# A dilated-attention and RG-LRU block on eight cores: the band masks made by GpSimd selects in place of mask matmuls

**Profile.** The page is one execution under the profiler, slowest core; times in us unless marked ns, Lnnn a source line. Parts: engine busy times, 40 slices in busy tenths (PEclk is TensorE's granted clock), DMA queues, the critical chain, the costliest instruction groups (busy, mean ns, idle before and its releaser), DMA issues.

```text
span 1348.9 us, 24165 instructions; the slowest of 8 cores (1333.7 to 1348.9 us)
## 1 busy us (share of the span) xinstructions
PE 1149.0 (85%) x7984; PEld 576.1 (43%) x7984; DVE 879.3 (65%) x1125; ACT 545.6 (40%) x716; POOL 213.8 (16%) x243
## 2 busy tenths in 40 slices
PE   2799997899979999799728888888888599999982
PEld 0355744447535565356413333333333244444430
DVE  1456657675675846657265888988888434666676
ACT  1243242332433333333106888888889221111110
POOL 3232222241322312222000000000002100000001
PEclk9899999999998999899659999999999799999996
DMA  9981101111101101110001001000008920122122
GB/s 166 178 153 17 19 11 29 17 17 17 25 11 22 18 9 25 17 17 10 1 9 32 1 17 17 16 17 1 9 3 133 205 51 0 63 79 73 68 78 78
DMA packets 29751, 58.33 MB, mean 43 GB/s; under 512 B 2496, under 2 KB 10816, under 8 KB 29632
## 3 DMA queue, kind: packets, MB, share of 16 engines
q0 software_dynamic: 22000, 33.38, 16.1%
q1 hardware_dynamic: 7632, 23.41, 5.4%
HBM read 81.76 MB, written 8.39 MB: 67 GB/s over the span
## 4 chain that ended last, share of the span: by engine, by line
PE 65%; DVE 15%; issue 8%; DMA 5%; ACT 4%; POOL 1%; DVEq 1%; another core or an unknown queue 0%; POOLq 0%; ACTq 0%
PE pA L395 25%; PE pA L492 9%; DVE s_arena L782 4%; PE pSS L432 4%; DMA s_XT<-xT 3%; PE pX L395 3%; PE pY L622 2%; PE pSS L622 2%; PE pB L410 2%; PE pA L561 2%; DMA s_arena<-wlp 2%; PE pSS L435 2%; DVE s_arena L895 2%; PE pY L561 1%; PE pT L585 1%
## 5 line engine op out<-in xcount | busy, mean ns | idle before, releaser
L395 PE MATMUL pA<-s_XT,s_wbf 128*128 128x512 bf16 (+1 forms) x1472 | 357.0, 388 | 44.4 <-DMA s_XT<-xT 33.1
L395 PEld LDWEIGHTS pA<-s_XT,s_wbf 128*128 128x128 bf16 x1472 | 140.7, 100 | 228.2 <-issue 83.9
L1021 POOL TENSOR_TENSOR s_arena<-s_arena 128x512 f32<-128x512 bf16 (+1 forms) x120 | 141.7, 1180 | 390.0 <-ACT s_arena L679 368.8
L658 ACT ACTIVATE s_arena<-pSS 128x1024 bf16<-128x1024 f32 x96 | 98.2, 1023 | 150.1 <-PE pSS L445 149.7
L679 ACT ACTIVATE s_arena<-pA,s_cst 128x512 bf16<-128x512 f32 (+1 forms) x120 | 81.1, 676 | 175.7 <-PE pA L395 168.8
L765 DVE TENSOR_TENSOR s_arena<-s_arena 128x512 bf16<-128x512 f32 (+1 forms) x120 | 131.2, 1094 | 19.5 <-DVE s_arena L758 17.3
L492 PE MATMUL pA<-s_wbf,s_XT 128*128 128x128 bf16 x2208 | 142.8, 226 | 0.0
L758 DVE TENSOR_TENSOR s_arena<-pB,s_arena 128x512 f32<-128x512 f32 (+1 forms) x120 | 81.2, 676 | 93.3 <-PE pB L410 89.7
L492 PEld LDWEIGHTS pA<-s_wbf,s_XT 128*128 128x128 bf16 x2208 | 136.6, 127 | 11.2 <-issue 8.6
L395 PE MATMUL pA<-s_XT 128*128 128x512 bf16 x512 | 119.0, 386 | 5.9 <-ACT s_arena L724 5.9
L802 DVE TENSOR_TENSOR s_arena<-pA,s_arena 128x512 bf16<-128x512 f32 (+1 forms) x72 | 48.2, 669 | 85.3 <-PE pA L492 85.1
(11 more groups left out here) (134 smaller groups left out, 1657.8 us busy)
## 6 DMA issues: line engine op xcount, KB each, us to landing
s_wbf<-win POOLq DMA_DIRECT2D x56, 256.0 KB, 3.9
s_XT<-xT POOLq DMA_DIRECT2D x8, 1024.0 KB, 50.0
s_arena<-xres SPq DMA_DIRECT2D x16, 512.0 KB, 3.5
y<-s_arena SPq DMA_DIRECT2D x16, 512.0 KB, 2.6
s_arena<-tab SPq DMA_DIRECT2D x16, 256.0 KB, 9.0
s_XT<-win POOLq DMA_DIRECT2D x16, 256.0 KB, 14.5
s_arena<-wlp POOLq DMA_DIRECT2D x8, 256.0 KB, 15.1
s_arena<-wo POOLq DMA_DIRECT2D x8, 256.0 KB, 22.1
```

Of the source, the lines that this page charges most:

```text
L395: ins = pe.matmul(dst, lhsT=w[:, 128 * kc:128 * kc + 128], rhs=mov(kc), start=(kc == 0), stop=(kc == 7))
L658: act.activation(out=PP[step % 2], in_=pSS[:, 0:1024], func=AF.Exp, scale=0.125).then_inc(s_ex, 1)
L1021: pool.tensor_tensor(out=t1[rope % NT1][:, 0:cols], in0=kn[rope % NKN][:, 0:cols], in1=tabs[0 if half == "m" else 2][:, c0:c0 + cols], op= ...
```

**Starting point.**

| what | value |
|---|---|
| time, median of 3 runs | 1350.5 us (1349.69 to 1351.02) |
| profiled execution: its span, slowest core | 1348.9 us |
| spans of the 8 cores | 1333.7 to 1348.9 us |
| median of the cores, die 0 and die 1 | 1344.3 us, 1341.5 us |
| mean granted TensorE clock, die 0 and die 1 | 0.946, 0.945 |
| busy share: TensorE, VectorE, ScalarE, GpSimd | 85%, 65%, 40%, 16% |
| chain that ended last: TensorE, VectorE, issue, DMA, ScalarE, GpSimd | 65%, 15%, 8%, 5%, 4%, 1% |

**Computes.**

```python
proj = x @ w_in + b_in            # x: (4, 4096, 1024); q, k, v of 3 head groups, gates, LRU input
q, k = rope(q), rope(k)
for g, (window, dilation) in enumerate(((128, 1), (512, 4), (2048, 16))):
    # positions regrouped by residue mod dilation; blocks of 128 queries
    # against [previous block, current block] of keys
    dist = qi + 128 - ki          # qi in 0..127, ki in 0..255
    band = (dist >= 0) & (dist <= 128)
    valid = band & (not_first_block | (ki >= 128))
    s = where(valid, q @ k.T * 64 ** -0.5, -1e30)
    o_g, lse_g = softmax(s) @ v, logsumexp(s)
attn = sum_g softmax_g(lse)[g] * o_g          # times SiLU gate, projected
# beside it: causal conv of 4 taps -> RG-LRU scan -> SiLU gate, projected
# merge by sigmoid gates, w_out, residual, LayerNorm
```

**Patch.** The mask matmuls are left out, and the first score matmul opens the bank. After the exponential, GpSimd sets the probabilities outside the band to zero by two `affine_select` operations for each step, one over the four previous-block tiles and one over the four current-block tiles (512 columns each, bf16). The weighted sums wait for them (`s_mk`) and no longer for the exponential (`s_ex`). Where the halo is absent, the halo's k bias and v bias are multiplied by the flag 0, so that its values are zero, and its column of ones for the sums is the flag. `NP` is a name for the number of probability buffers, still 2. On GpSimd a step's selects stand behind the rotary product of the slot at whose end the step's scores stand, by the same `points(u)` as on the other engines.

```diff
-D_HBIN, D_HBR, D_HBI, D_HSC, D_SC1, D_FBU, D_TMP, NCST2 = 0, 72, 80, 88, 96, 104, 112, 128
-B_ID, B_PM, B_ONES, B_MASK, NCB = 0, 128, 256, 320, 1344
+D_HBIN, D_HBR, D_HBI, D_HSC, D_SC1, D_FBU, D_TMP, D_FBK, NCST2 = 0, 72, 80, 88, 96, 104, 112, 128, 140
+B_ID, B_PM, B_ONES, B_HONES, NCB = 0, 128, 256, 320, 384
...
@@ -155,7 +155,8 @@
         KT = [cv.bf16(4096) for _ in range(2)]
         QT = [cv.bf16(2048) for _ in range(2)]
         VT = [cv.bf16(4096) for _ in range(2)]
-        PP = [cv.bf16(1024) for _ in range(2)]
+        NP = 2
+        PP = [cv.bf16(1024) for _ in range(NP)]
         NKN, NT1 = 3, 2
         kn = [cv.bf16(512) for _ in range(NKN)]
         t1 = [cv.f32(512) for _ in range(NT1)]
...
                 step = 8 * u + c
-                first = p0 < d
                 off = 2048 // d
                 kcol = lambda hh, s, m: by_residue(KT[u % 2], d, s, off + m, off + m + 128)[64 * hh:64 * hh + 64]
                 qcol = lambda hh, s, m, cnt: by_residue(QT[u % 2], d, s, m, m + cnt)[64 * hh:64 * hh + 64]
                 if step:
                     pe.wait_ge(s_ex, step)
-                for hh in range(2):
-                    pe.matmul(pS[hh], lhsT=ident, rhs=mask((0 if d == 16 else 256) if first else 512), start=True, stop=False)
                 pe.wait_ge(s_rope, ROPES[u])
                 for hh in range(2):
-                    pe.matmul(pS[hh][:, 0:128], lhsT=kcol(hh, s0, m0 - 128), rhs=qcol(hh, s0, m0, 128), start=False, stop=False)
+                    pe.matmul(pS[hh][:, 0:128], lhsT=kcol(hh, s0, m0 - 128), rhs=qcol(hh, s0, m0, 128), start=True, stop=False,
+                              skip_group_check=True)
                 if s0 == s1:
                     for hh in range(2):
-                        pe.matmul(pS[hh][:, 128:384], lhsT=kcol(hh, s0, m0), rhs=qcol(hh, s0, m0, 256), start=False, stop=False)
+                        pe.matmul(pS[hh][:, 128:384], lhsT=kcol(hh, s0, m0), rhs=qcol(hh, s0, m0, 256), start=False, stop=False,
+                                  skip_group_check=True)
                 else:
                     for hh in range(2):
-                        pe.matmul(pS[hh][:, 128:256], lhsT=kcol(hh, s0, m0), rhs=qcol(hh, s0, m0, 128), start=False, stop=False)
+                        pe.matmul(pS[hh][:, 128:256], lhsT=kcol(hh, s0, m0), rhs=qcol(hh, s0, m0, 128), start=False, stop=False,
+                                  skip_group_check=True)
                     for hh in range(2):
-                        pe.matmul(pS[hh][:, 256:384], lhsT=kcol(hh, s1, m1 - 128), rhs=qcol(hh, s1, m1, 128), start=False, stop=False)
+                        pe.matmul(pS[hh][:, 256:384], lhsT=kcol(hh, s1, m1 - 128), rhs=qcol(hh, s1, m1, 128), start=False, stop=False,
+                                  skip_group_check=True)
                 for hh in range(2):
-                    ins = pe.matmul(pS[hh][:, 384:512], lhsT=kcol(hh, s1, m1), rhs=qcol(hh, s1, m1, 128), start=False, stop=True)
+                    ins = pe.matmul(pS[hh][:, 384:512], lhsT=kcol(hh, s1, m1), rhs=qcol(hh, s1, m1, 128), start=False, stop=True,
+                                    skip_group_check=True)
                 ins.then_inc(s_S, 1)
 
             def weighted(u, c):
                 d, ((s0, m0, p0, c0), (s1, m1, p1, c1)) = blocks(u, c)
                 step = 8 * u + c
-                bank, P2 = XY[step % 3], PP[step % 2]
+                bank, P2 = XY[step % 3], PP[step % NP]
                 pe.wait_ge(s_vk, VS[u])
-                pe.wait_ge(s_ex, step + 1)
+                pe.wait_ge(s_mk, step + 1)
                 if step >= 3:
                     pe.wait_ge(*done_acc(step - 3))
                 if s0 == s1:
@@ -460,7 +464,7 @@
                 for summed in range(2):
                     for i, (tile, lo, hi, at) in enumerate(parts):
                         for hh in range(2):
-                            lhs = ones64 if summed else VT[u % 2][:, 128 * tile + 64 * hh:128 * tile + 64 * hh + 64]
+                            lhs = (hones64 if tile < d else ones64) if summed else VT[u % 2][:, 128 * tile + 64 * hh:128 * tile + 64 * hh + 64]
                             to = 256 * summed + at
                             ins = pe.matmul(bank[64 * hh:64 * hh + 64, to:to + hi - lo], lhsT=lhs, rhs=P2[:, 512 * hh + lo:512 * hh + hi],
                                             start=(summed == 0 and i == 0), stop=(summed == 1 and i == len(parts) - 1),
@@ -653,9 +657,9 @@
             def exps(u, c):
                 step = 8 * u + c
                 act.wait_ge(s_S, step + 1)
-                if step >= 2:
-                    act.wait_ge(s_pv, step - 1)
-                act.activation(out=PP[step % 2], in_=pSS[:, 0:1024], func=AF.Exp, scale=0.125).then_inc(s_ex, 1)
+                if step >= NP:
+                    act.wait_ge(s_pv, step - NP + 1)
+                act.activation(out=PP[step % NP], in_=pSS[:, 0:1024], func=AF.Exp, scale=0.125).then_inc(s_ex, 1)
 
             for u in range(13):
                 at = points(u)
@@ -676,7 +680,8 @@
                             if rope >= NKN:
                                 act.wait_ge(s_t1, rope - NKN + 1)
                                 act.wait_ge(s_pm, rope - NKN + 1)
-                            act.activation(out=kn[rope % NKN][:, 0:cols], in_=src, func=AF.Identity, bias=col(C_BIN + c),
+                            bias = col2(D_FBK + c - 12) if half == "h" else col(C_BIN + c)
+                            act.activation(out=kn[rope % NKN][:, 0:cols], in_=src, func=AF.Identity, bias=bias,
                                            scale=1.0).then_inc(s_ev, 1)
                             rope += 1
                         n += 1
@@ -744,6 +749,7 @@
             dve.wait_ge(s_lam, 2)
             ts(D_HSC, D_HSC + 8, cst2[:, D_TMP + 8:D_TMP + 16], -4.0).then_inc(s_const, 1)
             ts(D_SC1, D_SC1 + 8, cst2[:, D_TMP + 8:D_TMP + 16], -8.0).then_inc(s_const, 1)
+            ts(D_FBK, D_FBK + 12, cst[:, C_BIN + 12:C_BIN + 24], col(C_FLAG)).then_inc(s_const, 1)
             dve.wait_ge(s_const, NCONST)
 
 
@@ -799,9 +805,10 @@
                                 dve.wait_ge(s_pv, 8 * (u - 1))
                             at_b = 128 * (4 * (u % 3) + u // 3)
                             bias = vb[:, at_b:at_b + 128].unsqueeze(1).to_broadcast([128, cols, 128])
-                            dve.tensor_tensor(out=VT[u % 2][:, 128 * half:128 * half + 128 * cols].rearrange("p (a c) -> p a c", c=128),
-                                              in0=pA[n % 2][:, 0:128 * cols].rearrange("p (a c) -> p a c", c=128), in1=bias,
-                                              op=ALU.add).then_inc(s_vk, 1)
+                            dve.scalar_tensor_tensor(out=VT[u % 2][:, 128 * half:128 * half + 128 * cols].rearrange("p (a c) -> p a c", c=128),
+                                                     in0=bias, scalar=col(C_FLAG) if half < DILS[u % 3] else 1.0,
+                                                     in1=pA[n % 2][:, 0:128 * cols].rearrange("p (a c) -> p a c", c=128),
+                                                     op0=ALU.mult, op1=ALU.add).then_inc(s_vk, 1)
                             vs += 1
                         elif kind == "s":
                             sl = slice(c0, c0 + 512)
@@ -1007,8 +1014,21 @@
 
             n = rope = ev = 0
             nextw = NW
+
+            def keep(u, c):
+
+                step = 8 * u + c
+                p = PP[step % NP].rearrange("p (b w t) -> p b w t", w=2, t=128)
+                pool.wait_ge(s_ex, step + 1)
+                pool.affine_select(out=p[:, :, 0, :], in_=p[:, :, 0, :], pattern=[[0, 4], [-1, 128]], base=0, channel_multiplier=1,
+                                   compare_op=ALU.is_ge, fill=0.0)
+                pool.affine_select(out=p[:, :, 1, :], in_=p[:, :, 1, :], pattern=[[0, 4], [1, 128]], base=0, channel_multiplier=-1,
+                                   compare_op=ALU.is_ge, fill=0.0).then_inc(s_mk, 1)
+
             for u in range(12):
-                for kind, k, half, c0, cols in SLOTS[u]:
+                at = points(u)
+                for i in range(len(SLOTS[u])):
+                    kind, k, half, c0, cols = SLOTS[u][i]
                     while nextw < 44 and (WDONE[nextw - NW][1] <= n - 1 if WDONE[nextw - NW][0] is s_pj else False):
                         load_w(nextw)
                         nextw += 1
@@ -1022,6 +1042,11 @@
                                            in1=tabs[0 if half == "m" else 2][:, c0:c0 + cols], op=ALU.mult).then_inc(s_t1, 1)
                         rope += 1
                     n += 1
+                    for k in at[i]:
+                        if k < 8:
+                            keep(u - 1, k)
+            for k in range(8):
+                keep(11, k)
 
 
             for s_, v_ in ATT_END:
@@ -1098,13 +1123,7 @@
         pm[partner, m] = 1.0
     cb[:, B_PM:B_PM + 128] = pm
     cb[:, B_ONES:B_ONES + 64] = 1.0
```

(15 more changed lines are left out.)

**Effect.** Faster: a run takes 1.6% less time than it did.

The changed kernel takes 1328.1 us, median of 4 runs (1326.77 to 1330.92). Against the kernel before on the same chip its time is 0.9836 of it, 95% interval 0.9821 to 0.9850: about 22 us less. Some executions of a kernel run in a slower state, with a lower granted clock on one die: the medians here count every run, the ratios and their intervals leave those out, so the two can differ by 2 or 3 us. The profiled execution spans 1325.7 us, its cores 1311.6 to 1325.7 us.

What follows compares the result with a forecast made beforehand. The prediction took TensorE as the limit in the attention, busy 522.12 of 560 us. It summed 1350.5 - 36 (masks) + 10 (tail) + 12 (short gaps) + 5 (VectorE) = 1341.5 us and predicted 1341 us, between 1317 and 1377.

Steps and rivals of the forecast that it cites:

- What the mask matmuls are worth: In the attention on TensorE: removing two mask matmuls saves 0.54 us a step, 48 us over 88 steps, three quarters counted: 36 us.
- The length of a select: On GpSimd, between exponential and weighted sum: 1.0 to 1.1 us a select, estimated from the 1180 ns product; about 2.2 us a pair.
- The tail: Last unit's eight steps, no projections between: selects in series add 2.2 us, masks' removal saves 0.97; 8 x 1.3, about 10 us more.
- The short gaps: Steps one slot apart in units of 14 slots: selects make weighted sums late by 0.3 to some 1 us; 16 gaps, about 12 us.
- VectorE beside a busier GpSimd: GpSimd works 200 us more beside VectorE, whose operations may stretch; rotary products queue behind the selects: about 5 us.
- The other side: Select of 2 us: tail pays 25 us, 16 short gaps 40 us, time about 1370 us; slower by over 0.2%: 0.37.

**Why the prediction named the right side and too small a gain.**

The change took 22 us off 1350.6 us; about 9 us were forecast (to 1341 us). The main cause of the gain is the removed work on TensorE: with the mask matmuls gone and the selects left out too, the kernel took 1308.9 us, 42 us less than before, and the selects give 20 us of that back. The forecast failed in the length of the selects.

- **What the mask matmuls are worth.** The forecast counted 0.54 us in each of 88 steps, 48 us, and kept three quarters, 36 us, for the sake of other waits. The tail is the eight steps of the last unit, which have no projections between them. Without the selects, the stretch up to it became 648.2 - 613.6 = 34.6 us shorter. This term was right in size, though the quarter was an allowance that no row priced. On one core, TensorE's busy time fell by 41.7 us only, with a granted clock of 0.95 up to the tail and not 0.96, and its waits for VectorE grew by 6.4 us. With VectorE's reciprocals shortened in both kernels the busy time fell by 46.6 us at the same clock (0.99), and 11.8 us came back as waits for VectorE's rotary product, at the places where the sums are divided.
- **The length of a select.** The forecast took 1.0 to 1.1 us from the two-operand GpSimd product of 1180 ns, and 2.2 us for a pair. This is the step that failed, and it sized the terms for the tail and for the short gaps: a select took 0.63 us alone and 0.65 to 0.69 us in the mean, and a pair puts 1.35 us between the exponential and the weighted sum. The Trainium skill, GPSIMD Engine Reference, section 3.1, gives about 1.8 cycles an element as the best case of a tight loop, with 769 ns for 512 elements, and some 2.6 for a two-input `tensor_tensor`; by that page a select is estimated at 0.77 us and, at its 1.2 GHz, the product at 1.11 us. The trace has 0.63 us, below that best case, and about 1.18 us; the measured times decide. They agree that the product is much the longer, but one of its operands and its result are f32 where a select reads and writes bf16, and no run here parts the two causes.
- **The tail.** Forecast: 8 x 1.3, about 10 us more (2.2 less 0.97 us is 1.23, which also makes about 10). Measured: 3.3 us over seven of the eight steps (31.1 to 34.4 us). The mechanism, selects in series and masks gone, was right: a tail step takes 3.58 us with neither, 4.54 with masks, 4.93 with selects, 5.90 with both. With three selects in a step, near a pair's forecast length, the tail grew by 8.9 us.
- **The short gaps.** Sixteen gaps between steps hold only one projection. Forecast: the weighted sums late in all 16, 12 us. In the changed kernel 5 are late, by 5.2 us in all. With masks and selects both there are 16, but 13 of them are in short gaps and 3 in gaps of two slots, so that the number agrees in part by luck. In the changed kernel the twelve short gaps of the later units each follow a wait of 2.70 to 4.26 us for VectorE, and in eleven of them the projection in the gap is slowed enough to hide the selects: in one of them the granted clock is 0.50 and it takes 3.56 us instead of 2.02. In the one where it ran in 1.90 us, TensorE was ready for the weighted sum 0.71 us after the exponential's end, and the sum was 0.89 us late.
- **VectorE beside a busier GpSimd.** Forecast: 5 us. TensorE's waits for the rotary product are 32.4 us in the changed kernel and 32.4 us without the selects, on the slowest core of each, and the rotary sums take 1101 and 1103 ns. Nothing of these 5 us shows there. The two terms for gaps and VectorE, 17 us, stand against 620.3 - 613.6 = 6.7 us.
- **The sum again, by stretch.** Up to the tail -27.9 us (forecast -36 + 17 = -19), tail +3.3 (forecast +10), behind it +1.0, which no term had and no run explains: -23.4 us in the mean span of the cores, by rounding not quite the sum of the three.
- **The other side.** The forecast gave 1370 us for a pair of 4 us. That was far too kind. With three selects, 2.11 us, the kernel already took 0.9977 of before, a gain of 3 us; with four, 2.70 us, it took 1397.5 us, by its ratio 44 us more than before. A two-slot step has about 2.8 us between the end of the exponential and its weighted sum. Once the selects, which took up to 1.08 us each beside VectorE, pass it, some 58 of the 88 steps pay and not only the 16 short ones. At the length it assumed, the forecast's 1341 us would also have been too low, by some 6 us (1347.5 us measured at 2.11 us). The kernel's gain rests on a margin: with 0.76 us more on GpSimd in a step, all but 3 us of it is gone.

**What to carry to other kernels.**

Moving work from a full engine to an idle one paid here as long as its latency fits the room between producer and consumer; read that room from the timeline (end of the exponential to the start of the weighted sum, for one and for two slots) before counting busy shares, since the cost was small below it and steep above. Do not price one GpSimd operation from another with more operands and other types: the select took 0.63 us and the product 1.18. Where another engine's bursts already stop the full one, a part of a gain there turns into a longer wait: here twelve reciprocals of VectorE and what follows them hold up the slots, and shortening the reciprocals alone was worth 60 us (0.954 of before), more than the whole of this change.

**What the runs showed of the hardware.**

- An affine select over 128 x 512 bf16 in place, with an inner run of 128 elements in steps of 256, took 0.63 us on GpSimd, and two of them started 0.59 us apart; the product of two operands of 512 columns (bf16 and f32 in, f32 out) took about 1.18 us.
- The same select took 1.08 us where VectorE's sum of two SBUF operands (0.72 us) ran beside it, and VectorE's product of two SBUF operands took 1.49 us instead of 0.69 where GpSimd's product (1.16 us) ran beside it. The Trainium skill, GPSIMD Engine Reference, section 1, says that GpSimd shares its SBUF interfaces with VectorE and that they contend where VectorE has two SBUF inputs; these rows agree.
- TensorE's granted clock was higher where it had been idle less. With the reciprocals short and the waits for VectorE gone, its mean over the stretch up to the tail rose from 0.96 to 0.99 in the kernel with masks, and the busy time of the same 5330 matmuls fell from 576.7 to 561.2 us.
